# The end of a decoder step: own banks for the last scatter, squares by pairs, and an addition moved into the turning matmuls

## What was changed

The last scatter writes its four steps to bank pairs 4-5, 6-7, 2-3 and 4-5 in place of one shared pair. Squares are taken and summed pair by pair, eight `ones` matmuls with no folding. The square root's table is asked for ahead of the last scaling of an expert's rows. The scaled branch is no longer added to x on VectorE: x is multiplied by the identity into PSUM (which turns it), and the scaled branch is multiplied by the identity onto it, one group of 8 matmuls for each block of tokens (128, 128 and 8 rows). The scaling goes by tokens 0-127 and then the rest. ScalarE copies the first block and half of the second, VectorE the samples and the other half; the stores leave from SP's queue, the first block by itself.

```diff
+        last_of = [psum[:, b:b + 2, :] for b in (4, 6, 2, 4)]
@@ SP
+            sp.wait_ge(sem["y_first"], 1)
+            sp.dma_start(O["y_p"][0, 0:Q, :], xtok[:, 0:D]).then_inc(sem["y_rows_out"], 16)
+            sp.wait_ge(sem["y_copied"], 3)
+            sp.dma_start(O["y_p"][0, Q:S, :], xtok[:, D:2 * D]).then_inc(sem["y_rows_out"], 16)
+            sp.dma_start(O["y_s"][:, 0, :], xtok[0:B, NQ * D:(NQ + 1) * D]).then_inc(sem["y_rows_out"], 16)
@@ TensorE
+            def turn_x(c):
+                for k in range(KT):
+                    pe.matmul(out_of(c, k), x[:, k, tokens_of(c)], ident[:, :], start=k % 4 == 0, stop=False)
+            def add_turned(c, half, last):
+                for k in range(KT)[half]:
+                    ins = pe.matmul(out_of(c, k), facc[:, k, tokens_of(c)], ident[:, :], start=False, stop=k % 4 == 3)
+                if last:
+                    ins.then_inc(sem["y_turned"], 1)
...
-                    for c in range(2):
-                        pe.wait_ge(sem["sq_folded"], c + 1)
-                        ins = sum_tiles(hf, ms[:, 0, 0:T], HT * c, HT * c + HT // 2, last=HT + HT // 2)
+                    pe.wait_ge(sem["scat_added"], ADDED + 2)
+                    for c, ks in enumerate(PAIRS):
+                        pe.wait_ge(sem["sq_ready"], squares(v) + c + 1)
+                        ins = sum_tiles(hf, ms[:, 2, 0:T], ks.start, ks.stop)
...
+                            turn_x(0)
+                            pe.wait_ge(sem["ys_ready"], 1 + E)
                             for s in range(4):
-                                scatter(s, E)
+                                if s == 3:
+                                    pe.wait_ge(sem["scat_added"], ADDED + 1)
+                                for j in range(2):
+                                    k = 2 * s + j
+                                    for y in (yshi, yslo):
+                                        ins = pe.matmul(last_of[s][:, j, 0:T], y[:, k * P:(k + 1) * P], pickT[:, :], ...)
...
-            for c in range(NQ + 1):
-                for k in range(KT):
-                    ins = pe.transpose(..., x[:, k, c * Q:c * Q + rows], ident[:, :])
+            pe.wait_ge(sem["scat_added"], ADDED + 3)
+            turn_x(1)
+            pe.wait_ge(sem["scat_added"], ADDED + 4)
+            turn_x(NQ)
+            for half, ks in enumerate(HALVES):
+                pe.wait_ge(sem["x_ready"], 8 * L - 4 + half + 1)
+                add_turned(0, ks, half == 1)
+            pe.wait_ge(sem["x_ready"], 8 * L - 4 + 3)
+            add_turned(NQ, slice(0, KT), True)
+            for half, ks in enumerate(HALVES):
+                pe.wait_ge(sem["x_ready"], 8 * L - 4 + 3 + half + 1)
+                add_turned(1, ks, half == 1)
@@ ScalarE
-                    for ks in HALVES:
+                    for c, ks in enumerate(HALVES if v == 1 else PAIRS):
+                        if v > 1:
+                            act.wait_ge(sem["scat_added"], ADDED + c + 1)
...
+                            if last:
+                                act.preload_act_table(ACT.Sqrt)
...
+            act.wait_ge(sem["y_turned"], 1)
+            act.activation(xtok[:, 0:D], psum[:, 0:2, :]..., ACT.Copy).then_inc(sem["y_first"], 1)
+            act.wait_ge(sem["y_turned"], 3)
+            act.activation(xtok[:, D + D // 2:2 * D], psum[:, 3, :], ACT.Copy).then_inc(sem["y_copied"], 1)
@@ VectorE
-                norm_inv(v)
-                for ks in HALVES:
-                    then(dve.tensor_tensor(src[:, ks, :], src[:, ks, :], bc(rs[:, 0, :], 1, [P, HT, T]), ALU.mult))
...
+                for c, toks in enumerate((slice(0, Q), slice(Q, T))):
+                    then(dve.reciprocal(rs[:, 0, toks], rs[:, 0, toks]))
+                    if c:
...
+                    toks = slice(c * Q, (c + 1) * Q)
+                    for ks in HALVES:
+                        for t in range(KT)[ks]:
+                            ins = dve.scalar_tensor_tensor(out=src[:, t, toks], in0=src[:, t, toks], scalar=g[:, t, 0:1],
+                                                           in1=rs[:, 0, toks], op0=ALU.mult, op1=ALU.mult)
+                        ins.then_inc(sem["x_ready"], 1)
...
-            for c in range(NQ + 1):
-                dve.tensor_copy(xtok[0:rows, c * D:(c + 1) * D], msf[0:rows, ...]).then_inc(sem["y_copied"], 1)
+            dve.wait_ge(sem["y_turned"], 2)
+            dve.tensor_copy(xtok[0:B, NQ * D:(NQ + 1) * D], psum[0:B, 4:6, :]...).then_inc(sem["y_copied"], 1)
+            dve.wait_ge(sem["y_turned"], 3)
+            dve.tensor_copy(xtok[:, D:D + D // 2], psum[:, 2, :]).then_inc(sem["y_copied"], 1)
```

More of the change, by code:

```diff
@@ L18 @@
 raw_full0 raw_full1 raw_full2 raw_full3 raw_full4 raw_full5 mod_full0 mod_full1 hi_ready lo_ready w_used acc_free0 acc_free1
-sq_ready sq_folded ssq_ready root_ready h_act h_ready xs_hi xs_lo mod_ready a_exp
+sq_ready ssq_ready root_ready h_act h_ready xs_hi xs_lo mod_ready a_exp
 conv_part conv_done xc_ready tail_turned tail_ready tail_out
@@ L31 @@
 h_turned htok_hi htok_lo g_built gathered hg_ready gw_turned gw_ready gate_ready gu_done gu_turned gt_hi gt_lo
-ys_hi ys_ready scattered scat_added moe_done
-route_arg y_normed merged y_turned y_copied y_out dve_chain""".split()
+ys_hi ys_ready scattered scat_added y_first
+route_arg y_normed merged y_rows_out y_turned y_copied y_out dve_chain""".split()
 def hybrid_ssd_chunkmlp_moe_step(nc, A, O):
@@ L520, in hybrid_ssd_chunkmlp_moe_step @@
         BUSY = (18, 22)
+        ADDED = 1 + 4 * E
         def xs(part):
@@ L644, in _ @@
                     behind_first(E - 1, True)
+            sp.wait_ge(sem["y_first"], 1)
[3 more added lines that the diff above has]
+            sp.dma_start(O["y_s"][:, 0, :], xtok[0:B, NQ * D:(NQ + 1) * D]).then_inc(sem["y_rows_out"], 16)
+            sp.wait_ge(sem["y_rows_out"], 16 * (NQ + 1))
         @block.gpsimd
@@ L736, in _ @@
                     pool.memset(yslo[:, :].bitcast(F32), 0.0).then_inc(sem["ys_ready"], 1)
[L737 to L741, removed]
+            pool.wait_ge(sem["y_out"], 16)
             pool.wait_ge(sem["tail_out"], 32 * L)
@@ L755, in sum_tiles, with tokens_of, out_of @@
                 return ins
+            def tokens_of(c):
+                return slice(c * Q, c * Q + (Q if c < NQ else B))
+            def out_of(c, k):
+                rows = Q if c < NQ else B
+                return psum[0:rows, 2 * c + k // 4, (k % 4) * P:(k % 4 + 1) * P]
+            def turn_x(c):
[6 more added lines that the diff above has]
+                    ins.then_inc(sem["y_turned"], 1)
             def keep_busy(count):
@@ L1263, in picked @@
                             pe.wait_ge(sem["gw_ready"], 2 + e)
+                            turn_x(0)
+                            pe.wait_ge(sem["ys_ready"], 1 + E)
                             for s in range(4):
-                                scatter(s, E)
+                                if s == 3:
[3 more added lines that the diff above has]
+                                    for y in (yshi, yslo):
+                                        ins = pe.matmul(last_of[s][:, j, 0:T], y[:, k * P:(k + 1) * P], pickT[:, :],
+                                                        start=y is yshi, stop=y is yslo)
+                                ins.then_inc(sem["scattered"], 1)
                     by_twos(pe, picked)
@@ L1268, in _ @@
                     all_tokens(pe, expert)
+                    pe.wait_ge(sem["scat_added"], ADDED + 4)
+                    turn_x(0)
                 norm(4 * l + 4)
-            pe.wait_ge(sem["x_ready"], 8 * L - 2)
-            for c in range(NQ + 1):
-                rows = Q if c < NQ else B
-                if c >= 2:
-                    pe.wait_ge(sem["y_copied"], c - 1)
-                for k in range(KT):
-                    ins = pe.transpose(ms[0:rows, 2 * (c % 2) + k // 4, (k % 4) * P:(k % 4 + 1) * P],
-                                       x[:, k, c * Q:c * Q + rows], ident[:, :])
-                ins.then_inc(sem["y_turned"], 1)
+            pe.wait_ge(sem["scat_added"], ADDED + 3)
+            turn_x(1)
+            pe.wait_ge(sem["scat_added"], ADDED + 4)
+            turn_x(NQ)
[7 more added lines that the diff above has]
+                add_turned(1, ks, half == 1)
         @block.scalar
@@ L1297, in norm_rs @@
                 act.wait_ge(sem["ssq_ready"], v)
-                act.activation(rs[:, 0, :], ms[:, 3 if v == 1 else 0, 0:T], ACT.Sqrt, bias=eps[:, 0:1],
+                act.activation(rs[:, 0, :], ms[:, 3 if v == 1 else 2 if v == 4 * L else 0, 0:T], ACT.Sqrt, bias=eps[:, 0:1],
                                scale=1.0 / D).then_inc(sem["root_ready"], 1)
@@ L1651, in _ @@
                         expert(E - 1, 1 + FT // MT, True)
-                    act.wait_ge(sem["moe_done"], 1)
                 if l % 2:
@@ L1655, in _ @@
                 norm_rs(4 * l + 4)
+            act.wait_ge(sem["y_turned"], 1)
```

(30 more changed lines are left out.)

## What the kernel has to compute

```python
def rmsnorm(x, g):
    y = x * lax.rsqrt(jnp.mean(x * x, axis=-1, keepdims=True) + EPS)
    return y * g

# layer l = 1, the last:
f = moe_swiglu(h, router_w, router_b, exp_wg, exp_wu, exp_wd)   # top 2 of 8 experts, summed into f
x = x + g2 * rmsnorm(f, ffn_post_g)
return x    # y_prompt (1, 256, 1024), y_sample (8, 1, 1024)
```

## Baseline

| | before |
|---|---|
| median of 3 runs (lowest, highest) | 1851.48 us (1850.86, 1851.77) |
| span of the profiled execution | 1853.9 us |
| PE / DVE / ACT / POOL busy over the span | 95% / 72% / 57% / 4% |
| last matmuls of the last expert, by the chain of waits | up to 1816.75 us |
| from there to the end of the span | 37.1 us |
| DVE / PE / ACT busy in that stretch | 17.1 / 12.8 / 4.9 us |

### Profiler output for the unedited kernel

The page is one execution under the profiler, slowest core; times in us unless marked ns, Lnnn a source line. Parts: engine busy times, 40 slices in busy tenths (PEclk is TensorE's granted clock), DMA queues, the critical chain, the costliest instruction groups (busy, mean ns, idle before and its releaser), DMA issues.

```text
span 1853.9 us, 33896 instructions
## 1 busy us (share of the span) xinstructions
PE 1764.7 (95%) x13432; PEld 1646.0 (89%) x13432; DVE 1334.3 (72%) x1403; ACT 1047.8 (57%) x1107; POOL 66.2 (4%) x107
## 2 busy tenths in 40 slices
PE   6999998999999999999898999999999999999994
PEld 4889997988999999998787989899999989898993
DVE  3767848653444597967746888788887888788884
ACT  2445654443334346645345767677776767767771
POOL 5001100000000001100000000000000000000000
PEclk8899999999999999998897999999999999999996
DMA  9889732448885346752426999999999999999980
GB/s 279 279 276 316 221 115 91 148 138 277 284 284 176 123 152 203 244 176 70 147 70 212 346 347 346 337 315 351 346 349 299 354 346 351 313 334 353 346 297 24
DMA packets 379500, 465.13 MB, mean 251 GB/s; under 512 B 10403, under 2 KB 351603, under 8 KB 379378
## 3 DMA queue, kind: packets, MB, share of 16 engines
q1 hardware_dynamic: 372370, 441.65, 72.0%
q0 software_dynamic: 6720, 20.86, 3.7%
q10 hardware_dynamic: 304, 1.08, 0.2%
HBM read 452.84 MB, written 10.92 MB: 250 GB/s over the span
## 4 chain that ended last, share of the span: by engine, by line
PE 88%; DVE 6%; ACT 3%; issue 1%; DMA 1%; DVEq 0%; POOL 0%; SPq 0%; ACTq 0%; POOLq 0%
PE psum L406 23%; PE psum L415 11%; PE psum L1215 9%; PE psum L1220 9%; PE psum L1217 9%; PE psum L1239 4%; PE psum L1243 4%; PE psum L1240 4%; PE psum L455 2%; PE psum L754 2%; PE psum L1174 1%; PE psum L1191 1%; PE psum L1200 1%; PE psum L919 1%; PE psum L876 1%
## 5 line engine op out<-in xcount | busy, mean ns | idle before, releaser
L370 DVE TENSOR_TENSOR wlo<-raw,whi 128x2048 fp32r<-128x2048 f32 x219 | 501.7, 2292 | 107.9 <-ACT whi L365 107.1
L365 ACT ACTIVATE whi<-raw 128x2048 fp32r<-128x2048 f32 x219 | 418.4, 1912 | 31.2 <-PE psum L1243 30.1
L348 DVE TENSOR_TENSOR wlo<-raw,whi 128x2048 fp32r<-128x2048 f32 x113 | 258.7, 2290 | 192.1 <-ACT whi L343 192.1
L406 PE MATMUL psum<-xhi,whi 128*128 128x264 f32 x1584 | 236.0, 303 | 32.5 <-ACT xhi L1306 20.5
L343 ACT ACTIVATE whi<-raw 128x2048 fp32r<-128x2048 f32 x113 | 216.3, 1914 | 84.9 <-PE psum L406 48.3
L406 PEld LDWEIGHTS psum<-xhi,whi 128*128 128x128 f32 x1584 | 213.2, 199 | 52.7 <-issue 39.6
L406 PE MATMUL psum<-xhi,wlo 128*128 128x264 f32 x1584 | 216.1, 290 | 0.0
L415 PE MATMUL psum<-xlo,whi 128*128 128x264 f32 x1584 | 212.6, 288 | 0.0
L1215 PE MATMUL psum<-whi,hghi 128*128 128x256 f32 x1408 | 202.3, 286 | 2.6 <-issue 1.7
L415 PEld LDWEIGHTS psum<-xlo,whi 128*128 128x128 f32 x1584 | 203.7, 193 | 0.0
L406 PEld LDWEIGHTS psum<-xhi,wlo 128*128 128x128 f32 x1584 | 203.2, 193 | 0.0
(11 more groups left out here) (368 smaller groups left out, 1937.5 us busy)
## 6 DMA issues: line engine op xcount, KB each, us to landing
raw<-in_exp_wd_dram SPq DMA_DIRECT2D x76, 1024.0 KB, 4.8
raw<-in_exp_wg_dram SPq DMA_DIRECT2D x72, 1024.0 KB, 5.9
raw<-in_exp_wu_dram SPq DMA_DIRECT2D x72, 1024.0 KB, 6.5
raw<-in_w_in_dram SPq DMA_DIRECT2D x52, 1024.0 KB, 5.1
raw<-in_w_mod_dram SPq DMA_DIRECT2D x17, 1024.0 KB, 5.5
hf<-in_exp_wu_dram SPq DMA_DIRECT2D x16, 1024.0 KB, 6.0
hf<-in_exp_wg_dram SPq DMA_DIRECT2D x16, 1024.0 KB, 6.4
hf<-in_exp_wd_dram SPq DMA_DIRECT2D x12, 1024.0 KB, 4.8
```

The costliest lines, as they stand in the source:

```text
L348: dve.tensor_tensor(wlo[slot], raw[slot], whi[slot].bitcast(F32), ALU.subtract) \
L365: act.activation(whi[j % R3], raw6[slot], ACT.Copy).then_inc(sem["hi_ready"], 1)
L370: dve.tensor_tensor(wlo[j % R3], raw6[slot], whi[j % R3].bitcast(F32), ALU.subtract) \
L406: ins = pe.matmul(out, w[slot][:, k, j * P:(j + 1) * P], hi(k), start=first and k == 0, stop=last and k == nk - 1)
```

## On the chip

Faster: a run takes 0.54% less time than it did.

| | before | after |
|---|---|---|
| median of 20 runs (lowest, highest) | 1849.51 us (1840.54, 1854.96) | 1839.34 us (1828.00, 1850.49) |
| ratio of the times, 95% interval | 1 | 0.9946 (0.9932 to 0.9961) |
| span of the profiled execution | 1853.9 us | 1848.8 us |
| tail: from the scaling of the last expert's rows to the end of that span | 37.1 us | 27.0 us |

The medians differ by 10.2 us, and the tails of the two traces by 10.1 us (1853.9 - 1816.79 against 1848.8 - 1821.81). The profiled execution of the changed kernel was its longest of the 20, and most of that lateness lies ahead of its tail. So the spans do not measure the change, and the tails do, with one trace of each kernel; in another trace with the same TensorE code the sums of the tail took 1.7 us less (the experiment with the stores).

What follows compares the result with a forecast made beforehand. The prediction took the 37 us chain behind the last expert, alternating between TensorE, VectorE and ScalarE, as the bound; shorter scatter, sums, scaling and stores move the end from 1853.9 to about 1840.5, 13 us less: 1838.5 us, range 1835 to 1844.

Steps and rivals of the forecast that it cites:

- Scatter: Last expert's scatter: with own banks the four additions follow one another, the last ending near 1823.0 not 1826.6, about 3.7 us earlier.
- Sums: Eight matmuls summing squares, right behind the scatter, full clock mostly holding: end near 1825.5 instead of 1832.5, folding gone.
- Scaling and turning: Behind the sums: scaling 6.7 us against 8.1, five turning groups 10 us; TensorE ends near 1835.5, copies near 1836.2.
- Stores: Program's end: 4.5 us from the stores' issue, against 6.4 before, with one block gone ahead and no GpSimd issue.
- The way to slower: Clock stays at 0.50 in the tail: sums 7.8 us, five groups 19, TensorE ends near 1851, time 1855.5; slower: chance 0.03.

Runs made afterwards that it cites:

- the experiment with the stores: The changed kernel with its three output stores put back on GpSimd's queue, same places and waits; 1833.23 us in one run, tail 26.9 us against 27.0.

## Review

### Why the prediction was right, and where 3 us of it went

The kernel became faster by 10.2 us (1849.51 to 1839.34 us, medians of 20 runs), and the main cause is that the chain at the end of the program, in which TensorE, VectorE and ScalarE take turns, became shorter: its 37.1 us in the trace became 27.0. The prediction had said 1838.5 us and 13 us less. That the time came within 0.8 us of it is in part luck: the saving was 2.8 us smaller than forecast, but the old kernel's median over 20 runs was also 2.0 us below the 1851.5 of three runs from which the forecast started. By parts:

- **Scatter, right.** The four additions were to follow one another with banks of their own, 3.7 us saved; they took 2.5 us in place of 6.6, 4.0 saved. With the banks alone put into the old kernel the four additions took 3.2 us and the tail fell from 37.1 to 33.4 us. They took 3.2 rather than 2.5, because TensorE's clock fell during the scatter; in the changed kernel x's turning fills the wait ahead of it and the clock stays at 1.00.
- **Sums, wrong.** This is the step that failed: that the sums would follow the scatter at once and run at the full clock, over by about 2.5 us behind the last addition. They were over 7.5 us behind it, later by 1.6 us than in the old kernel's 5.9. TensorE stood for 3.00 us between the scatter and the sums, and the sums took 5.49 us at a mean granted clock of 0.69. The experts stand in one branch of an If, and TensorE leaves it by a jump over the other branch to the sums. With the sums and all that follows on TensorE put ahead of that jump, the wait was gone, the sums took 3.80 us at 1.00, they ended 2.8 us behind the last addition, and the tail was 22.4 us. So of the 5.0 us by which the forecast had the sums over too early, the jump is 3.0 and the clock 1.7; 0.3 was left with both gone. In the old kernel the same jump cost nothing that the trace shows: there TensorE's 2.71 us ahead of the sums ended with VectorE's folding, and the change took the folding off the path. The fall of the clock came in one trace and not in another: with the same TensorE code and only the stores moved, the gap was 3.10 us and the sums took 3.80 us at 1.00. What in the jump takes the time, and what decides whether the clock falls behind it, stays open.
- **Scaling and turning, right.** From the square root to the last copy 10.7 us were forecast and 10.1 measured (14.7 before). With the addition put back on VectorE, the scaling of the old kernel and plain transposes it was 13.8. TensorE sets the pace there: its groups run from the sums to the last copy without a break, 3.63 and 5.82 us at a clock of 1.00.
- **Stores, right and a little too cautious.** From the last copy to the end it took 3.6 us, where the forecast's times left 4.3 and 6.7 had been before. With the stores back on GpSimd's queue it was 5.1 us: the queue saves 1.5 us, and the other 1.6 are put down to the block gone ahead, which no run changed by itself.

The sum of the parts is 4.0 - 1.6 + 4.6 + 3.1 = 10.1 us. The forecast had 13.4 us of span: 5.0 us too early at the sums, some 1.7 us too late in the other three. The way to slower that it had named, a clock at half throughout, did not come; the clock fell for the sums alone, and in one trace with the same TensorE code not even there. (That way's own terms, 1.3, 3.9 and 9 us more than the forecast's 1835.5, end TensorE's work at 1849.7 and not, as it says, near 1851.) No run took the squares by pairs alone.

### What to carry to other kernels

When an end of a program is made shorter, look at what each engine's instruction stream does between its last work and its next: here TensorE's jump over an untaken branch cost 3 us that no wait showed. In the old kernel, where another engine was slower, it showed nowhere, and with the work that follows put inside the branch the 3 us were gone. Read a change of a few microseconds from the stretch of the trace that it touches: here most stages that a variant left alone agreed within 0.1 us, while whole runs of one kernel lay 22 us apart. The exceptions are stages over which TensorE's clock differed: 7.5 against 5.9 us up to the square root, 14.7 against 14.3 from there to the last copy. Work put into a wait can cost the chain nothing: x's turning did not delay the scatter (3.3 us from the scaling of the rows to the first addition, with it and without), and in the three kernels that had it the clock was at 1.00 over the scatter.

### What the runs showed of the hardware that had not been expected

- The old kernel, the one with own banks alone and the one with the addition on VectorE leave TensorE idle for 2.6 us ahead of the scatter, and in all three the clock fell during the scatter (0.64, 0.62 and 0.73 over it). In the three kernels with x's turning in that wait it stayed at 1.00. No run changed this alone.
- Asking early for the square root's table brought nothing: ScalarE loaded it at 1815.41, loaded another ahead of the first square at 1822.94, and the square root's once more at 1828.32, 1.28 us each. All three lay in idle time. In the old kernel the squares had needed no load, so here the square root's table does not serve them.
- Runs of one kernel differ by more than the change is worth (1828.0 to 1850.5 us for the changed one), and the time goes with the mean granted clock: a span of 1826.2 us had 0.982, one of 1848.8 us 0.968 (both of the changed kernel). The scaling of the last expert's rows began at 1821.81 us in one trace and at 1804.29 in another whose instructions up to there are the same on TensorE.
